# Norm vectors spread by products with ones, and the D diagonals formed and stored in tiles 1 and 2 of the first feed-forward phase

## What was changed

The three norm rows are loaded once each, to partitions 0, 32 and 64, and TensorE multiplies each with a row of ones into PSUM, from where VectorE (the first) and ScalarE (the other two) copy them to the buffers of the norm vectors. The identity and these rows are the first DMAs of SyncE's queue, ahead of the input rows. The diagonals are formed in other buffers (two of one group each, in turn), four groups in tile 1 and four in tile 2, each behind a cast issue of the mixer's weights, and SyncE stores each group by itself, ahead of the residual rows of the tile. The last gate and up cast follows the ones before it directly.

```diff
-    DGF, DCOL = F["YT"][:, 0:256], F["YT"][:, 256:272]
-    a = Arena(GUB - 8192, GUB)
-    DGX = a.get([128, 8, 512], BF16)
+    ht = F["HT"].rearrange("p a b -> p (a b)")
+    NVR, ONR = ht[:, 18 * 512:22 * 512].bitcast(F32), ht[:, 17 * 512:17 * 512 + 256].bitcast(F32)
+    hs = F["HS"].rearrange("p a b -> p (a b)")
+    DGF, DCOL = hs[:, 0:512].bitcast(F32), hs[:, 512:544].bitcast(F32)
+    DGX = [F["XNS"].rearrange("p a b -> p (a b)"), hs[:, 544:1056]]
...
+        def norm_rows():
+
+            pe.wait_ge(*NVd.at("nv"))
+            for i in range(3):
+                for half in range(2):
+                    p = bank(2 * i + half, ((DVEd if i == 0 else ACTd), ("nw", i, half)))
+                    pe.matmul(p[:, :], ONR[32 * i:32 * i + 1, :], NVR[32 * i:32 * i + 1, half * 512:(half + 1) * 512], start=True, stop=True).then_inc(*PEd.up(("nwp", i, half)))
...
+        norm_rows()
         ffn(0)
...
+                for i in (1, 2):
+                    for half in range(2):
+                        a.wait_ge(*PEd.at("nwp", i, half))
+                        a.activation(out=F["NW"][i][:, half * 512:(half + 1) * 512], in_=BANK[2 * i + half][:, :], func=AF.Copy).then_inc(*ACTd.up(("nw", i, half)))
...
+        for half in range(2):
+            v.wait_ge(*PEd.at("nwp", 0, half))
+            v.tensor_copy(F["NW"][0][:, half * 512:(half + 1) * 512], BANK[half][:, :]).then_inc(*DVEd.up(("nw", 0, half)))
         ffn(0)
...
-                for j in range(4, 10):
+                for j in range(4, 11):
                     cast_ffn1(j, False)
-                g.wait_ge(*DCd.at("dcol"))
-                for gg in range(8):
-                    diag(gg)
-                g.wait_ge(*DGOd.at("diag"))
-                cast_ffn1(10, False)
...
                         cast_mixer(ci)
                         ci += 1
+                        if t in (1, 2):
+                            diag(4 * t - 4 + fc // 4)
...
+            else:
+                g.wait_ge(*DCd.at("dcol"))
+            if gg >= 2:
+                g.wait_ge(*DGOd[gg % 2].at(gg - 2))
+            dg = DGX[gg % 2]
             for j in range(2):
                 c = 2 * gg + j
                 g.tensor_tensor(out=DGF[:, j * 128:(j + 1) * 128], in0=ID[:, :], in1=bc(DCOL[:, c:c + 1], [128, 128]), op=ALU.mult).then_inc(*PLd.up())
             g.wait_ge(*PLd.now())
-            g.tensor_copy(DGX[:, gg, 0:256], DGF).then_inc(*PLd.up())
+            g.tensor_copy(dg[:, 0:256], DGF).then_inc(*PLd.up())
             g.wait_ge(*PLd.now())
-            g.tensor_tensor(out=DGX[:, gg, 256:512], in0=DGF, in1=DGX[:, gg, 0:256], op=ALU.subtract).then_inc(*PLd.up(("diag", gg)))
+            g.tensor_tensor(out=dg[:, 256:512], in0=DGF, in1=dg[:, 0:256], op=ALU.subtract).then_inc(*PLd.up(("diag", gg)))
...
+                if not ph and t in (1, 2):
+                    for gg in range(4 * t - 4, 4 * t):
+                        q.wait_ge(*PLd.at("diag", gg))
+                        q.dma_start(out=DGS[gg], in_=DGX[gg % 2]).then_inc(*DGOd[gg % 2].up((gg,)))
...
+        q.dma_start(out=ID[:, :], in_=consts_d[:, C_ID:C_ID + 128]).then_inc(*CSTd.up(("const",)))
+        for i in range(3):
+            q.dma_start(out=NVR[32 * i:32 * i + 1, :], in_=nv[i:i + 1, :]).then_inc(*(NVd.up(("nv",)) if i == 2 else NVd.up()))
         for r in FT[0]:
             nx_load(0, r)
-        q.dma_start(out=ID[:, :], in_=consts_d[:, C_ID:C_ID + 128]).then_inc(*CSTd.up(("const",)))
-        for i, row in enumerate((0, 1, 2)):
-            q.dma_start(out=F["NW"][i], in_=nv[row:row + 1, :].partition_broadcast(128).rearrange("p a b -> p (a b)")).then_inc(*(NWd.up((0,)) if i == 2 else NWd.up()))
...
-        q.wait_ge(*PLd.at("diag", 7))
-        q.dma_start(out=DGS.rearrange("g p c -> p g c"), in_=DGX).then_inc(*DGOd.up(("diag",)))
         ffn(0)
```

More of the change, by code:

```diff
@@ L362, in build @@
     NWd = Progress(nc, "nw_full", table, 16)
+    NVd = Progress(nc, "norm_rows_full", table, 16)
     CSTd = Progress(nc, "const_full", table, 16)
@@ L373, in build @@
     DCd = Progress(nc, "dcol_full", table, 16)
-    DGOd = Progress(nc, "diag_stored", table, 16)
+    DGOd = [Progress(nc, "diag_stored%d" % i, table, 16) for i in range(2)]
     DGd = Progress(nc, "diag_full", table, 16)
@@ L993, in turned_row @@
                 a.wait_ge(*PEd.at("o1", 3, 3))
+            if r.sample and not ph:
+                a.wait_ge(*DGOd[0].at(6))
             out = F["XNS"] if r.sample else F["XNT"][:, :, r.s * 128:(r.s + 1) * 128]
@@ L1476, in normed_row @@
             if r.i == 0:
-                v.wait_ge(*NWd.at(ph))
+                v.wait_ge(*(NWd.at(ph) if ph else DVEd.at("nw", 0, 1)))
                 if ph:
@@ L1492, in post @@
                 if not ph and r.i == 0:
-                    v.wait_ge(*PLd.at("diag", 7))
+                    v.wait_ge(*ACTd.at("nw", 2, 1))
                 if ph and r.i == 0:
@@ L1533, in ffn @@
                         n = fc % 8 + 1
+                        if not ph:
+                            v.wait_ge(*DGOd[1].at(7))
                         v.wait_ge(*ACTd.at("sgs", ph, fc // 8))
@@ L1919, in vector_program @@
         v.memset(SS[:], 0.0).then_inc(*DVEd.up())
+        v.memset(ONR, 1.0).then_inc(*DVEd.up())
         v.memset(RS[:], 0.0).then_inc(*DVEd.up(("setup",)))
         v.wait_ge(*DVEd.at("setup"))
+        for half in range(2):
+            v.wait_ge(*PEd.at("nwp", 0, half))
+            v.tensor_copy(F["NW"][0][:, half * 512:(half + 1) * 512], BANK[half][:, :]).then_inc(*DVEd.up(("nw", 0, half)))
         ffn(0)
```

## The program it belongs to

```python
def layer(x, pos, rg_h0, rg_buf, ssd_h0, ssd_buf, p):
    x = x + 0.5 * rmsnorm(swiglu(rmsnorm(x, p['n_ffn1_pre']), p['ffn1_wg'], p['ffn1_wu'], p['ffn1_wd']),
                          p['n_ffn1_post'])
    mix, new = mixer(rmsnorm(x, p['n_mix_pre']), pos, rg_h0, rg_buf, ssd_h0, ssd_buf, p)
    x = x + rmsnorm(mix, p['n_mix_post'])
    x = x + 0.5 * rmsnorm(swiglu(rmsnorm(x, p['n_ffn2_pre']), p['ffn2_wg'], p['ffn2_wu'], p['ffn2_wd']),
                          p['n_ffn2_post'])
    return x, new

def rmsnorm(x, w):
    y = x * lax.rsqrt(jnp.mean(x * x, axis=-1, keepdims=True) + EPS)
    return y * w

def swiglu(x, wg, wu, wd):
    return (jax.nn.silu(x @ wg) * (x @ wu)) @ wd

# in mixer(), after the SSD scan: the skip with the vector D
y = (y + p['ssd_d'][:, None] * xh).reshape(b, l, SSD_INNER) * jax.nn.silu(z.astype(f32))
```

## Where the time went without the edit

| | us |
|---|---|
| time before, median of 3 runs | 2766.52 (2655.0 to 2783.65) |
| profiled execution, own time | 2657.62 |
| its span | 2656.5 (cores: 2636.0 to 2656.5) |
| TensorE matmul busy | 2237.5 (84%) |
| VectorE busy | 1419.4 (53%) |
| ScalarE busy | 1280.3 (48%) |
| GpSimd busy | 852.7 (32%) |
| DMA, mean over the span | 147 GB/s |

### One profiled run, no edit

One profiled execution on the slowest core, in us unless ns is written; L12 is line 12 of the kernel. 1 busy time (PEld: TensorE's weight loads), 2 busy tenths in 40 slices (PEclk: granted clock), 3 DMA queues, 4 the chain that ended last, 5 costly groups with the idle time before them and its releaser, 6 DMA issues.

```text
span 2656.5 us, 49358 instructions; the slowest of 8 cores (2636.0 to 2656.5 us)
## 1 busy us (share of the span) xinstructions
PE 2237.5 (84%) x14454; PEld 1170.5 (44%) x14454; DVE 1419.4 (53%) x2286; ACT 1280.3 (48%) x2380; POOL 852.7 (32%) x1509
## 2 busy tenths in 40 slices
PE   5889896994877789987999789986876799999898
PEld 2334443442444444544555445543433344545444
DVE  1132322224788787787787878786444334442312
ACT  2122322123777677776777777776654223322211
POOL 4221212112665454453444444443221011120100
PEclk9999998997998899998999999988987899999999
DMA  9984555457996456564443453244554967949331
GB/s 177 167 142 75 109 80 99 73 105 126 145 151 151 95 120 159 121 158 139 138 127 103 132 183 102 93 146 164 204 199 135 306 211 227 286 155 320 112 112 56
DMA packets 292564, 391.80 MB, mean 147 GB/s; under 512 B 126688, under 2 KB 225120, under 8 KB 286752
## 3 DMA queue, kind: packets, MB, share of 16 engines
q1 hardware_dynamic: 135648, 324.09, 36.5%
q0 software_dynamic: 156656, 64.56, 22.5%
HBM read 401.83 MB, written 98.04 MB: 188 GB/s over the span
## 4 chain that ended last, share of the span: by engine, by line
PE 40%; DVE 18%; DMA 12%; issue 12%; ACT 9%; POOL 4%; SPq 3%; DVEq 1%; ACTq 0%; another core or an unknown queue 0%; POOLq 0%
PE bank L489 7%; PE bank L492 7%; PE bank L521 5%; DVE arena L1562 5%; PE bank L541 4%; DMA o_sss<-arena 3%; DVE arena L1609 2%; PE bank L687 2%; DMA arena<-wd 2%; PE bank L715 2%; PE bank L697 2%; ACT arena L1217 1%; PE bank L557 1%; PE bank L705 1%; DMA arena<-mscr 1%
## 5 line engine op out<-in xcount | busy, mean ns | idle before, releaser
L1562 DVE SCALAR_TENSOR_TENSOR arena<-arena 128x512 f32<-128x512 f32 (+1 forms) x600 | 449.0, 748 | 91.6 <-ACT arena L1117 22.2
L541 PE MATMUL bank<-arena 128*128 128x512 bf16 (+1 forms) x1920 | 414.6, 366 | 62.7 <-ACT arena L1117 19.8
L1531 DVE TENSOR_TENSOR arena<-arena,bank 128x512 bf16<-128x512 f32 x176 | 120.8, 687 | 519.3 <-PE bank L492 482.7
L489 PE MATMUL bank<-arena 128*128 128x512 bf16 x1408 | 356.0, 399 | 40.5 <-DVE arena L1501 9.4
L492 PE MATMUL bank<-arena 128*128 128x512 bf16 x1408 | 338.6, 384 | 0.0
L1053 ACT ACTIVATE arena<-bank 128x512 f32<-128x512 f32 x176 | 104.5, 597 | 438.1 <-PE bank L489 433.5
L521 PE MATMUL bank<-arena 128*128 128x512 bf16 (+1 forms) x1320 | 290.4, 379 | 0.6 <-DVE arena L1862 0.6
L541 PEld LDWEIGHTS bank<-arena 128*128 128x128 bf16 x1920 | 166.9, 103 | 244.2 <-issue 110.6
L489 PEld LDWEIGHTS bank<-arena 128*128 128x128 bf16 x1408 | 135.0, 101 | 201.4 <-issue 69.5
L492 PEld LDWEIGHTS bank<-arena 128*128 128x128 bf16 x1408 | 140.1, 100 | 174.6 <-issue 14.9
L521 PEld LDWEIGHTS bank<-arena 128*128 128x128 bf16 (+1 forms) x1320 | 128.8, 99 | 148.8 <-issue 1.6
(11 more groups left out here) (273 smaller groups left out, 3969.0 us busy)
## 6 DMA issues: line engine op xcount, KB each, us to landing
arena<-uscr SPq DMA_DIRECT2D x160, 512.0 KB, 6.0
arena<-w2s SPq DMA_DIRECT2D x88, 512.0 KB, 7.8
arena<-mscr SPq DMA_DIRECT2D x32, 1280.0 KB, 7.9
arena<-x SPq DMA_DIRECT2D x48, 512.0 KB, 5.3
x<-arena SPq DMA_DIRECT2D x32, 512.0 KB, 6.1
arena<-sss SPq DMA_DIRECT2D x32, 512.0 KB, 8.8
o_sss<-arena SPq DMA_DIRECT2D x32, 512.0 KB, 9.6
arena<-xp SPq DMA_DIRECT2D x30, 512.0 KB, 5.2
```

Of the source, the lines that this page charges most:

```text
L489: ins = pe.matmul(pg[:, :], WG[:, k, o:o + 128], F["XNT"][:, k, :], start=k == 0, stop=k == 7)
L541: ins = pe.matmul(p[:, 0:t.T], slot[:, k * 256 + off:k * 256 + off + 128], X[:, k, 0:t.T], start=k == 0, stop=k == 7)
L1531: v.tensor_tensor(out=F["HT"][:, fc, :], in0=F["SG"][fc % 2], in1=BANK[2 * (fc % 2) + 1][:, :], op=ALU.mult).then_inc(*DVEd.up(("ht", ph, ...
L1562: v.scalar_tensor_tensor(out=xc[:, 0:T_], in0=wk[:, kk * sh:kk * sh + T_], scalar=PF[:, base + kk:base + kk + 1], in1=xc[:, 0:T_], op0=ALU ...
```

## Measured

The edit hardly moved the run time (-0.42%).

The changed kernel took 2648.4 us (median of 17 runs, lowest 2640.88), the kernel before 2658.38 us beside it (17 runs, lowest 2649.45). The ratio is 0.9958, with a 95% interval of 0.9946 to 0.997, so the change is worth 0.0042 x 2658.38 = 11.2 us (8.0 to 14.4 us). Both medians leave in a few disturbed runs; the ratio does not. The profiled execution has a span of 2649.6 us (cores: 2620.6 to 2649.6 us); the profile shows core 1, that of before showed core 5.

A forecast was written before the change was run, and what follows sets the result against it. The prediction took the kernel, where the change acts, to be bound by the arrival of its weights. Bytes 7 us, last cast's wait 1 us and clock 1.5 us summed to about 9.5 us, from 2657.6 to 2648 us, range 2634 to 2772.

The forecast's parts named there:

- The term for the bytes: Up to about 157 us: 2.5 MB less beside the weight casts, 9.3 us of engine time, counted as 7 us for overlap.
- The term for the last cast's wait: In tile 0, the last gate and up cast no longer waits 12.43 us for the diagonals' store; counted as 1 us.
- The earlier start: Before the first products: the first row starts some 5 us earlier, swallowed by the weights, so counted as no gain.
- The clock term: Behind TensorE's long pause ahead of 89.58 us: a shorter pause removes half the clock loss of slow matmul groups, 1.5 us.
- The way to the slower side: Tiles 1 and 2: late diagonals hold up SyncE's queue, each tile loses 12.43 us; about 2673 us, over 2% slower 0.02.

## Afterwards

### Why the prediction was right, and in which terms it was not

**The main cause, as forecast: fewer bytes beside the weight stream of tile 0.** The prediction was 2648 us and the kernel took 2648.4 us. Up to about 157 us the kernel waits for its weights on saturated DMA engines (on every core a DMA share of 1.17 to 1.19 from 36 to 130 us), and the change takes 2.5 MB out of that stretch. The end of tile 0's first down products (mean of the 8 cores, called the mark below) moved from 156.5 to 149.0 us, and the last cast of weights landed at 146.8 instead of 154.3 us. With 1.5 MB of useless broadcasts added to the changed kernel, behind all its early loads and so without a later start, the mark went back to 153.9 us and the last cast landed at 151.6 us; the time was no longer distinguishable from that of the kernel before (ratio 0.9999, 0.9976 to 1.0022, where the change has 0.9958). The Trainium skill, page "DMA: Bandwidth & Descriptors", section "Issuing engines are not separate DMA queues", says that DMAs issued by different engines run on the same 16 DMA engines and interleave. The trace agrees, as loads from SyncE's queue made the last cast from GpSimd's queue land 4.8 us later.

**The term for the bytes, 7 us, had the right size, in part by luck.** It was worked out as 2.5 MB at the rate of SyncE's queue (12.13 MB in 22.5% of 200 us), which gives 9.3 us, less 2.3 us for overlap. No row gave that allowance. Measured were 7.5 us at the mark. With only the diagonals moved the gain there was 4.3 us, with only the norm products 3.6 us; the two make 7.9 us, so at the mark the parts add within the scatter of about 1 us. By the timed ratios (0.9988 and 0.9986, each known to 5 to 7 us) neither half can be told from nothing.

**The term for the last cast's wait, 1 us, was not there.** The last gate and up cast waited 12.43 us for the store of the diagonals. With the diagonals formed and stored in tile 0 but no cast waiting, the mark stood at 153.5 us; with the wait left in (13.26 us in that trace) at 152.9 us. Between those kernels the down casts were issued at 72.77 and 79.53 us (core 3), without effect. The engines had a stock of casts, as the prediction said: before the change the first down cast was issued at 84.1 us and landed at 120.8 us, in the changed kernel it was issued at 57.3 us and landed at 112.5 us (means of the 8 cores). It was the store's 1 MB that cost, 3.9 to 4.5 us.

**The earlier start was rightly counted as nothing.** The first gate product moved from 38.3 to 34.4 us, and put back to 38.7 us by idle work on ScalarE, without a byte more, it left the mark at 149.1 us and the time at a ratio of 0.996. A TensorE that starts later only waits less for weights afterwards: its waits for them up to the mark were 12.4 us in the changed kernel and 9.9 us with the late start. The chain of waits of the changed kernel would have misled here: it runs through TensorE's gate and up products from 35 us on, as if the start set the end.

**The clock term, 1.5 us, should not have been a term.** Behind the long pause of the kernel before the granted clock was 0.50, its lower level, and the two matmul groups there took 3.57 and 3.07 us instead of 1.89. But this is TensorE time within a stretch in which 4.3 us of TensorE time turned out to be free, so it can't be added to the bytes. The saving itself came: what the gate and up groups of tile 0 took beyond their full speed fell from 4.8 to 3.1 us (1.89 us for 8 matmuls is full speed; means of the 8 cores), though not to nothing, as a group of 3.42 us after a pause of 2.33 us shows. With the late start it was 2.2 us, and the mark stood no earlier.

**Why the sum came out all the same.** Forecast were 9.5 us, of which 2.5 us were the two terms that fell. Measured were 11.2 us (8.0 to 14.4). Of these, 7.5 us are there at the mark and 9.7 us at the start of the mixer. The further 2.2 us arise in tiles 2 and 3 and on the way to the mixer: from tile 2's start to the mixer the one profiled execution of the kernel before took 326.8 us and those of the seven other kernels (the changed one and six variants of it) 323.0 to 325.5 us. Whether that belongs to the change or to that one execution is open. The forecast is therefore right by a bytes term of the right size, by two terms that brought nothing and by a remainder that is not explained. The stated range, 2634 to 2772 us, was as wide as the spread of the timed runs, and so says nothing about the mechanism.

**The way to the slower side didn't come.** Late diagonals were to hold up SyncE's queue in tiles 1 and 2. SyncE did wait for them, but the time from tile 1's start to tile 3's start was 274.6 us before and 273.5 us after. In the changed kernel GpSimd formed each group in some 2.3 us behind a cast issue. On core 1 SyncE issued the four stores of tile 1 from 209.32 to 233.76 us and waited 22.8 us for GpSimd's groups; its next load then stood until 246.41 us, because it waited a further 12.6 us for VectorE, so the diagonals did not hold it. These are the two rows of SyncE's timeline, and below the dots its two longest waits from 195 to 260 us:

```profile
209.32 24.44 SPq L2414 DMA_DIRECT2D dgs<-arena  x4
246.41 0.81 SPq L2373 DMA_DIRECT2D arena<-xp  x2
...
SPq L2413 <- POOL arena L2154: 22.8, 2, 14.3
SPq L2363 <- DVE arena L1500: 12.6, 1, 12.6
```

### What to carry to other kernels

While a stage waits for a weight stream on saturated DMA engines, count the bytes of everything else that moves in it, from other queues too: here 1 MB issued by SyncE cost 2 to 4.5 us of the end of a stream issued by GpSimd, and a vector of 1024 float32 numbers repeated over 128 partitions is 512 KB that TensorE can make from 4 KB. In such a stage don't add up engine time that the stream hides: an earlier start, an earlier issue and a faster matmul group in the gate and up products brought the end no nearer. A slow group behind the last wait is another matter, as nothing hides it: with the broadcasts put back, the last 16 matmuls of tile 0's first down products on core 6 took 5.30 us, where 8 take 1.89 us at full speed. A change of 0.4% is read best from marks averaged over all cores, together with the timed ratio, as the two need not agree for its parts; and where an experiment moves two things at once, as a first set of extra loads did, repeat it with the load at another place in the queue.

### What the runs showed that was not expected

- Order within SyncE's queue matters for small loads. Three extra broadcasts ahead of the carried rows made TensorE wait 5.41 us for a 64 KB load and moved its first gate product to 37.9 us; behind those rows it stayed at 34.2 us.
- The cost per byte differed: the 1 MB store cost 3.9 to 4.5 us, the 1.5 MB of broadcasts 3.2 to 4.9 us. With about 1 us of scatter in each mean of eight cores, part of that may be chance; no run explains the rest. The change also took packets out of SyncE's queue (4288 before, 2822 after, up to 200 us), and no run separates the cost of a byte from that of a packet.
- The granted clock need not show a slow group. With the start held back by ScalarE work, the stretch from 38 to 43 us on core 6 has a granted clock of 1.00 and holds a group of 3.37 us; with the extra broadcasts behind the early loads, the stretch from 47 to 51 us on core 0, with a like group of 3.57 us, has 0.50 (the lower level, 1.2 GHz). The window of the kernel with the late start, core 6 (us, then busy us of TensorE, weight loads, VectorE, ScalarE and GpSimd, granted clock, DMA share, GB/s):

```profile
38.00:43.00 5.00, 4.17 (x13) 1.65 (x14) 0.00 (x0) 0.79 (x2) 0.00 (x0) 1.00 1.21 255
```

and of the kernel with the extra broadcasts, core 0:

```profile
47.00:51.00 4.00, 3.63 (x9) 1.31 (x10) 0.00 (x0) 0.00 (x0) 1.76 (x2) 0.50 1.14 132
```
